# Hybrid decoder layer: the gate and up products of the first 1024 tokens carried out inside the attention stage

**Profile.** One profiled execution on the slowest core, in us unless ns is written; L12 is line 12 of the kernel. 1 busy time (PEld: TensorE's weight loads), 2 busy tenths in 40 slices (PEclk: granted clock), 3 DMA queues, 4 the chain that ended last, 5 costly groups with the idle time before them and its releaser, 6 DMA issues. The chain is left out here.

```text
span 2425.3 us, 56179 instructions; the slowest of 8 cores (2406.1 to 2425.3 us)
## 1 busy us (share of the span) xinstructions
PE 2161.2 (89%) x18611; PEld 1404.5 (58%) x18611; DVE 1164.7 (48%) x2713; ACT 1316.1 (54%) x2062; POOL 719.6 (30%) x617
## 2 busy tenths in 40 slices
PE   6799989867788888888888869999999999999998
PEld 1344444545555555555555537777777777777775
DVE  0375766367655535234331134555555555555554
ACT  1455555446578888888888913333333333333332
POOL 3276562045443423232221140111111111111111
PEclk9899999969899999999999979999999999999999
DMA  9743534253434423222110354011000011100000
GB/s 251 150 141 101 178 113 114 50 108 96 118 78 120 116 56 102 49 63 70 32 62 19 108 183 144 36 36 36 36 36 36 36 36 36 36 36 36 36 19 36
DMA packets 65121, 190.80 MB, mean 79 GB/s; under 512 B 10856, under 2 KB 36912, under 8 KB 61952
## 3 DMA queue, kind: packets, MB, share of 16 engines
q1 hardware_dynamic: 56688, 157.34, 19.9%
q0 software_dynamic: 8160, 29.86, 7.5%
HBM read 172.99 MB, written 61.64 MB: 97 GB/s over the span
## 5 line engine op out<-in xcount | busy, mean ns | idle before, releaser
L971 ACT ACTIVATE m_PT<-m_slot 128x1024 bf16<-128x1024 f32 (+2 forms) x768 | 723.2, 976 | 184.4 <-PE m_sum L905 63.5
L1312 ACT ACTIVATE f_A<-f_ring,pv 128x256 f32<-128x256 f32 x352 | 166.8, 474 | 569.0 <-PE f_ring L1267 568.8
L1337 DVE SCALAR_TENSOR_TENSOR f_t<-f_ring,pv,f_A 128x256 f32<-128x256 f32 x352 | 170.3, 484 | 455.3 <-ACT f_A L1312 455.2
L874 PE MATMUL m_slot<-m_qS,m_ksT 128*128 128x512 bf16 (+3 forms) x1152 | 332.2, 363 | 57.0 <-ACT m_PT L971 44.4
L905 PEld LDWEIGHTS m_sum<-w_V,m_PT 128*128 128x128 bf16 x5424 | 258.8, 99 | 157.3 <-issue 42.7
L905 PE MATMUL m_sum<-w_V,m_PT 128*128 128x65 bf16 x5424 | 290.6, 195 | 38.1 <-DVE m_tmp L1020 22.9
L1250 PE MATMUL f_down<-f_wf,f_act 128*128 128x512 bf16 x1152 | 302.2, 379 | 0.0
L1086 POOL TENSOR_TENSOR m_acc<-m_acc,m_tmp 128x256 f32<-128x256 f32 x128 | 92.7, 725 | 351.4 <-DVE m_tmp L1020 351.0
L1371 POOL TENSOR_TENSOR f_x1t<-f_x1t,f_tmpd 128x512 f32<-128x512 f32 x40 | 50.9, 1272 | 488.4 <-DVE f_tmpd L1330 488.4
L1339 DVE SCALAR_TENSOR_TENSOR f_t<-f_ring,pv,f_t 128x256 f32<-128x256 f32 x352 | 170.2, 484 | 37.1 <-DVE f_t L1337 0.5
L438 PE MATMUL p_big<-p_hT,wcr 128*128 128x512 bf16 x768 | 177.4, 381 | 0.0
(11 more groups left out here) (209 smaller groups left out, 3449.7 us busy)
## 6 DMA issues: line engine op xcount, KB each, us to landing
p_wr<-w_ada SPq DMA_DIRECT2D x8, 2304.0 KB, 10.8
w_ffn_scratch<-w_ffn POOLq DMA_DIRECT2D x22, 768.0 KB, 7.3
early<-x SPq DMA_DIRECT2D x32, 512.0 KB, 6.8
m_xr<-x SPq DMA_DIRECT2D x32, 512.0 KB, 9.4
out<-m_xr SPq DMA_DIRECT2D x32, 512.0 KB, 2.7
f_wf<-w_ffn_scratch SPq DMA_DIRECT2D x18, 768.0 KB, 23.7
f_x1t<-out SPq DMA_DIRECT2D x10, 1024.0 KB, 5.0
out<-f_x1t SPq DMA_DIRECT2D x10, 1024.0 KB, 4.2
```

Source lines behind the costliest of these rows:

```text
L874: m = E.matmul(out=o, lhsT=ksT[:, g, kt * 128:(kt + 1) * 128], rhs=qS[:, h, c0:c1], start=(i == 0), stop=not dg, skip_group_check=True)
L971: E.activation(out=PT[p % 3][:, 0:n], in_=slot[p % len(SLOTB)][:, 0:n], func=AF.Exp).then_inc(s_exp, 1)
L1312: E.activation(out=A0[k % 3][:], in_=ring[place["G", fb, c] % 4][:, 0:TBF], func=AF.Identity, scale=fw(0, c)).then_inc(s_A, 1)
L1337: E.scalar_tensor_tensor(out=tt[k % 3][:], in0=G[:, 1:TBF + 1], scalar=fw(1, c), in1=A0[k % 3][:], op0=ALU.mult, op1=ALU.add).then_inc(s_t ...
```

**Old kernel.**

| | us |
|---|---|
| median of 3 runs | 2427.49 (2424.14 to 2441.49) |
| the profiled execution | 2426.82 |
| its span in the trace (slowest core) | 2425.3 |
| PE / PEld busy | 2161.2 (89%) / 1404.5 (58%) |
| ACT / DVE / POOL busy | 1316.1 (54%) / 1164.7 (48%) / 719.6 (30%) |

**Computes.**

```python
attn = nsa_mixer(q, kc, vc, ks, vs, kw, vw, gates)     # 8 heads: compressed, selected, window branches
conv = gate_b * causal_dwconv(gate_c * xin, conv_mix_w[l])
mixed = concatenate([group_rms_norm(attn, ...), group_rms_norm(conv, ...)])
x = x + g1 * (mixed @ w_out[l])
h2 = rms_norm(x, norm2_g[l]) * (1.0 + sc2) + sh2
g_pre = causal_dwconv(h2 @ w_ffn_gate[l], conv_ffn_w[l])          # three taps over tokens
x = x + g2 * ((silu(g_pre) * (h2 @ w_ffn_up[l])) @ w_ffn_down[l])
```

**Patch.** For the first two 512-token blocks (NDB = 2) the norm, the transposes (H), the gate (G) and up (U) products and the activation move into attention, as fills. Their matmuls are 512 columns wide instead of 258 and 256. They are spread over the packs from window unit (3, 0) to selected unit (7, 5), at most about 1.7 fill matmuls per pack with the X steps counted in. Weights come back from DRAM chunk by chunk into three buffers; VectorE does the three taps and the products; ScalarE does a tanh in place of the SiLU, at least seven packs behind the gate product and the earlier up product where there is room; results go to a DRAM scratch. Sum banks are given out by the earliest free one instead of in turn. The feed-forward stage does 12 blocks in full and then, for the first 1024 tokens, the down product alone, from halves loaded from the scratch. The casts of the feed-forward weights to DRAM are issued in blocks 1 to 3 of attention.

```diff
+NDB = 2
+NM = NFB - 2 * NDB
...
+    seq = []
+    for b in range(NDB):
+        seq += [("H", b, j) for j in range(4)] + [("G", b, 0)]
+        for c in range(NFF):
+            seq += ([("G", b, c + 1)] if c + 1 < NFF else []) + [("U", b, c)]
+    lo_p, hi_p = first[at["W", 3, 0]], last[at["S", NTB - 1, 5]]
+    room = {}
+    for p in range(lo_p, hi_p):
+        busy = sum(min(hi, 8) - lo for f, lo, hi in before.get(p, []))
+        room[p] = max(0.0, 1.7 - busy) if len(packs[p]) == 2 else 0.0
+    total, parts = sum(room.values()), []
+    for k in seq:
+        f = len(fills)
+        fills.append(k + (0,))
+        if k[:2] == ("H", 0):
+            before.setdefault(first[at["S", 2, 3]] + 3 * k[2], []).append((f, 0, 8))
+        else:
+            parts += [(f, 0, 8, 2.0)] if k[0] == "H" else [(f, q, q + 1, 1.0) for q in range(8)]
+    need, done, got, i = sum(q[3] for q in parts), 0.0, 0.0, 0
+    for p in range(lo_p, hi_p):
+        got += room[p] * need / total
+        while i < len(parts) and done + parts[i][3] <= got + 1e-6:
+            before.setdefault(p, []).append(parts[i][:3])
+            done += parts[i][3]
+            i += 1
+    for f, lo, hi, _ in parts[i:]:
+        before.setdefault(hi_p, []).append((f, lo, hi))
...
+    def begin(key, p):
+        b = min(range(NSUM), key=lambda j: free_at[j])
+        assert holder[b] is None or holder[b] in ten, (key, p)
+        place[key], prev[key] = b, holder[b]
+        holder[b], free_at[b] = key, 1 << 30
...
+    act_s = dt("act_scratch", [2 * NDB, 128, NFF, TBF], "Internal", BF16)
...
+            tanh_at, sq2_at, pool_at = {}, {}, []
+            for b in range(NDB):
+                for s in range(4):
+                    sq2_at.setdefault(xdone[b] + 3 + 2 * s, []).append((b, s))
+                pool_at.append((xdone[b] + 12, b, None))
+                pool_at += [(xdone[b] + 13 + 3 * s, b, s) for s in range(4)]
+                for c in range(NFF):
+                    k = b * NFF + c
+                    q = min(max(end_of("G", b, c) + 7, end_of("U", (k - 2) // NFF, (k - 2) % NFF) + 7 if k > 1 else 0), end_of("U", b, c))
+                    assert q > end_of("G", b, c) and (k < 2 or q > end_of("U", (k - 2) // NFF, (k - 2) % NFF)), (b, c)
+                    tanh_at.setdefault(q, []).append(b * NFF + c)
...
-                mixc = [sb(f"mixc{i}", [128, 4, TB], BF16) for i in range(2)]
+                mixc = sb("mixc", [128, 4, TB], BF16)
+                xn2 = wcr[:].rearrange("p c n -> p (c n)")[:, 0:4096].rearrange("p (s d) -> p s d", s=4)
+                hT2 = wcr[:].rearrange("p c n -> p (c n)")[:, 4096:8192].rearrange("p (k t) -> p k t", k=8)
+                wst = [wcr[:].rearrange("p c n -> p (c n)")[:, 8192 + 2048 * i:10240 + 2048 * i] for i in range(2)] + [sb("wst2", [128, 2048], BF16)[:]]
+                tg = [hTf0[:].rearrange("p k t -> p (k t)")[:, 1024 * i:1024 * i + 1024].bitcast(F32) for i in range(2)]
+                th = [sb("th", [128, TB])[:], early[:, 3, 512:1024]]
+                ac = [sb(f"ac{i}", [128, TB], BF16) for i in range(2)]
...
+                            elif kind == "H":
+                                E.wait_ge(s_x2, 4 * (tb + 1))
+                                for kc in range(2):
+                                    for s in range(4):
+                                        m = E.transpose(out=o[:].bitcast(BF16)[:, kc * 512 + s * 128:kc * 512 + (s + 1) * 128],
+                                                        in_=xn2[:, s, (2 * i + kc) * 128:(2 * i + kc + 1) * 128], identity=ident_bf[:])
+                            elif kind in ("G", "U"):
+                                k = tb * NFF + i
+                                if lo == 0 and kind == "G":
+                                    E.wait_ge(s_ws[k % 3], 16 * (k // 3 + 1))
+                                    if i == 0:
+                                        E.wait_ge(s_rel, t_fill("H", tb, 3) + 1)
+                                for kc in range(lo, hi):
+                                    off = (1024 if kind == "U" else 0) + kc * 128
+                                    m = E.matmul(out=o[:], lhsT=wst[k % 3][:, off:off + 128], rhs=hT2[:, kc, :], start=(kc == 0), stop=(kc == 7),
+                                                 skip_group_check=True)
...
+                            for b, s in sq2_at.get(p, []):
+                                E.wait_ge(s_xadd, 2 * (4 * b + s) + 2)
+                                if b > 0:
+                                    E.wait_ge(s_rel, t_fill("H", b - 1, 3) + 1)
+                                    E.wait_ge(s_x2, 4 * b)
+                                E.activation(out=xn2[:, s, :], in_=xr[s][:], func=AF.Square, accum_out=ss2[:, s:s + 1]).then_inc(s_sq2, 1)
+                            for k in tanh_at.get(p, []):
+                                E.wait_ge(s_rel, t_fill("G", k // NFF, k % NFF) + 1)
+                                if k > 1:
+                                    E.wait_ge(s_rel, t_fill("U", (k - 2) // NFF, (k - 2) % NFF) + 1)
+                                E.activation(out=th[k % 2], in_=tg[k % 2], func=AF.Tanh, scale=0.5).then_inc(s_th, 1)
...
+                                elif kind == "H":
+                                    for q in range(2):
+                                        kc = 2 * j + q
+                                        d = E.tensor_scalar(out=hT2[:, kc, :], in0=src[:].bitcast(BF16)[:, q * 512:q * 512 + 512], scalar1=ab[:, 8 + kc:9 + kc],
+                                                            scalar2=mod[:, 8 + kc:9 + kc], op0=ALU.mult, op1=ALU.add)
+                                    d.then_inc(s_rel, 1)
+                                    if (tb, j) == (NDB - 1, 3):
+                                        E.wait_ge(s_rel, t + 1)
+                                        E.tensor_copy(out=hth[:], in_=hT2[:, :, TB - 2:TB])
+                                elif kind == "G":
+                                    k = tb * NFF + j
+                                    tk = tg[k % 2]
+                                    if k >= 2:
+                                        E.wait_ge(s_rel, t_fill("U", (k - 2) // NFF, (k - 2) % NFF) + 1)
+                                    E.tensor_scalar(out=tk, in0=src[:], scalar1=fw(2, j), scalar2=None, op0=ALU.mult).then_inc(*kd.up())
+                                    E.wait_ge(s_dve, kd.n)
+                                    E.scalar_tensor_tensor(out=tk[:, 1:TB], in0=src[:, 0:TB - 1], scalar=fw(1, j), in1=tk[:, 1:TB], op0=ALU.mult, op1=ALU.add).then_inc(*kd.up())
+                                    E.wait_ge(s_dve, kd.n)
+                                    if tb == 0:
+                                        E.scalar_tensor_tensor(out=tk[:, 2:TB], in0=src[:, 0:TB - 2], scalar=fw(0, j), in1=tk[:, 2:TB], op0=ALU.mult, op1=ALU.add).then_inc(*kd.up())
+                                        E.wait_ge(s_dve, kd.n)
+                                    else:
+                                        E.scalar_tensor_tensor(out=tk[:, 2:TB], in0=src[:, 0:TB - 2], scalar=fw(0, j), in1=tk[:, 2:TB], op0=ALU.mult, op1=ALU.add).then_inc(*kd.up())
+                                        E.scalar_tensor_tensor(out=tk[:, 0:2], in0=gh[:, j, :], scalar=fw(0, j), in1=tk[:, 0:2], op0=ALU.mult, op1=ALU.add).then_inc(*kd.up())
+                                        E.wait_ge(s_dve, kd.n)
+                                        E.scalar_tensor_tensor(out=tk[:, 0:1], in0=gh[:, j, 1:2], scalar=fw(1, j), in1=tk[:, 0:1], op0=ALU.mult, op1=ALU.add).then_inc(*kd.up())
+                                        E.wait_ge(s_dve, kd.n)
+                                    E.tensor_copy(out=gh[:, j, :], in_=src[:, TB - 2:TB]).then_inc(s_rel, 1)
+                                elif kind == "U":
+                                    k = tb * NFF + j
+                                    tk = tg[k % 2]
+                                    E.wait_ge(s_th, k + 1)
+                                    E.scalar_tensor_tensor(out=tk, in0=th[k % 2], scalar=1.0, in1=tk, op0=ALU.add, op1=ALU.mult).then_inc(*kd.up())
+                                    E.wait_ge(s_dve, kd.n)
+                                    if k >= 2:
+                                        E.wait_ge(s_as[k % 2], 16 * (k // 2))
+                                    E.scalar_tensor_tensor(out=ac[k % 2][:], in0=src[:], scalar=0.5, in1=tk, op0=ALU.mult, op1=ALU.mult).then_inc(s_rel, 1)
...
+                            while later_x2 and later_x2[0][0] <= tpack[t]:
+                                _, b, s = later_x2.pop(0)
+                                if s is None:
+                                    E.wait_ge(s_sq2, 4 * (b + 1))
+                                    E.tensor_scalar(out=rst2[:], in0=ss2[:], scalar1=1.0 / D, scalar2=EPS, op0=ALU.mult, op1=ALU.add).then_inc(*kp.up())
+                                    E.wait_ge(s_pool, kp.n)
```

(86 more changed lines are left out.)

137 lines of the change are left out of this document (86 added, 51 removed).

**After the run.** New time over old: 0.9886, so faster.

The changed kernel takes 0.9886 of the time of the kernel before, with a 95% interval from 0.9838 to 0.9934: it is faster by 1.1%, about 28 us (the two profiled executions are 26 us apart). Its profiled execution took 2401.17 us with spans of 2379.8 to 2399.6 us. Over all six executions the medians were 2453.79 us and 2434.49 us; three of the six after and two of the six before were lengthened because the cores of one die ran at a lower clock, and the ratio leaves these out.

What follows compares the result with a forecast made beforehand. It took TensorE to bound the feed-forward stage and ScalarE's exponential to pace attention: 2427 us, less 165 us given back, plus 85 us of attention growth (35 ScalarE, 35 coupling, 15 banks), makes 2347 us, range 2305 to 2395 us.

Steps and rivals of the forecast that it cites:

- The feed-forward stage: TensorE-bound stage after attention: four blocks fall from 61.9 to 19.4 us each, giving back 170 us, less 5 us.
- the allowance of 5 us for waits: In the feed-forward stage: some 5 us of the 170 us given back lost waiting on reloaded halves and drained banks.
- ScalarE's new work on the path: In attention: 44 tanh of about 0.6 us and 8 squares of about 1 us add an estimated 35 us.
- The coupling of two busy engines: In attention: TensorE and ScalarE, both near 93% busy with two score slots between them, wait more for each other: 35 us.
- one good pack: In attention: TensorE needs 0.43 us for scores plus 0.24 us for sums; 1.75 fills bring about 1.05 us, ScalarE's need.
- VectorE holding banks longer: In attention: VectorE gets 185 us more work, is 75 to 80% busy around 900 us, holds sum banks longer: 15 us.
- the way to a slower kernel: In attention: VectorE serves taps before sums, banks stay taken; 1.40 us per pack, 195 us growth, 2457 us; slower: chance 0.06.

**Why the prediction missed the size.**

The prediction was 2347 us, within 2305 to 2395 us, and 87% for faster by over 1%. The kernel is faster, but by 28 us and not by 80 us: the ratio is 0.9886 with an interval from 0.9838 to 0.9934.

**The main cause of the measured outcome.** The feed-forward stage gave back 173 us and attention took 148 us of it again. About half of attention's growth came because TensorE stood still for want of a sum bank and ran at half clock around these stands. Four sum banks take the products with V, the output projection and now the moved products, of which one is nearly always in progress and holds a bank. On core 7, from the place where the moved products begin to the last exponential, attention grew by 129.5 us. In that stretch TensorE's waits for VectorE to read a sum bank rose from 2 to 49 us, and running at 1.2 GHz cost 22 us more than before: together 69 of the 129.5 us, if every wait counts in full. With the kernel before and three sum banks in place of four, nothing else changed, the same waits rose to 35 us and attention grew by 69 us, 45 us of them in that stretch, with no work added. With one block moved instead of two the waits were 48 us and attention grew by 101 us, with two 49 us and 148 us. So this price doesn't go with the amount moved and falls due with the first block.

The rest, some 60 us on core 7, goes mainly with the moved work itself: the second block added 47 us to attention and brings 77 us of matmuls (352 of 0.215 us is 76 us, and the transposes), so only two fifths of them went into time that TensorE had free. What isn't shown is the share of three other things that the change brought: banks given out by the earliest free one instead of in turn, one buffer instead of two for the convolution's half of the projection's input, and the casts of weights in other blocks. No run has these without moved products; TensorE never waits for a load of that one buffer in the trace.

**The step of the prediction that failed.** It put 15 us on sum banks held longer and nothing on half clock. The traces show 47 us of added waits and 22 us of half clock in their place. For everything else in attention it had 70 us (35 for ScalarE, 35 for the coupling), where some 60 us are left in that stretch and 17 us came ahead of it (medians of the cores, 239 to 257 us).

**The feed-forward stage: right.** The prediction said that TensorE bounds it, that 42.5 us go with each of four blocks, and that about 5 us are lost to waits: 165 us in all. Measured from the last exponential to the end it was 1029 - 856 = 173 us. A full block takes 61.1 us in both kernels and not 61.9 us, a down-only block 19.2 us, so four blocks gave back 168 us. The other 5 us came at the ends of the stage: its first block takes 64.9 us instead of 68.8 us on core 7. TensorE is busy for 69.26 of 70 us in the down-only blocks, so the allowance of 5 us for waits wasn't needed.

**ScalarE's new work on the path, 35 us: wrong.** The tanh does take 0.62 us, as estimated. But ScalarE waits for TensorE in these packs, so the work falls mostly into its waits: with tanh and squares cut to 16 columns, some 25 us of ScalarE's work less, attention shortened by 7 us.

**The coupling of two busy engines, 35 us: not where the miss lies.** A pack is two banks of scores with one exponential. Most packs changed little: all that stayed under 1.6 us grew together by 43 us on core 7, while the long ones grew by 87 us. But the working was too simple. The prediction took the work of a pack from one good pack (0.67 us) and said that 1.75 moved or projection matmuls (fills) bring it to about 1.05 us. Over all packs the idle time of TensorE before was 161 of 664 us on one core, enough for the 154 us on paper. Only 46.5 us of it were used. A pack with two fill matmuls takes 1.11 us, while a pack with none or one took 1.02 to 1.10 us before (medians). The window blocks had no room for two: their packs took 1.16 us before with TensorE needing 0.9 us, it needs 1.27 us with the fills, more than the exponential's 1.02 us, and the last window block grew from 23 to 35 us. With the moved matmuls cut from 512 to 64 columns, 114 us of work less, attention shortened by just 35 us; TensorE still waited up to 5.5 us for a bank.

**VectorE holding banks longer, 15 us: the mechanism was right, the size was wrong, and the reason was a part only.** The prediction looked at VectorE's added load of 185 us, which would make it 75 to 80% busy around 900 us. The load measured is 172 us, and VectorE is 56% busy from 880 to 980 us. With its new passes cut to 64 columns, 95 us of its work less, attention shortened by 23 us, and stalls of 5.3 us remained. It is not only how much VectorE does that counts, but also that it is away for 6 us at a time, for the block selection and the normed heads, which it was before the change too: with four banks for sums and projection hardly anything waited for it (no wait of TensorE for VectorE over 0.7 us in that stretch), with one bank fewer TensorE stands still for up to 5.6 us. With the selection in four pieces, behind four successive reads, attention shortened by 19 us, 10 us of them where products are moved. The prediction named this chain as the way to a slower kernel, at 1.40 us per pack; it came at 1.30 us per pack (794 us for 611, against 664 us before), and still the kernel is faster, since the feed-forward stage gave back more.

**Half clock: not in the sum.** The granted clock of the stretch fell from 1.00 to 0.85 in a window block. From the first moved products to the last exponential core 7 has 65 us in all at 1.2 GHz in the changed kernel and 3 us before, in ten stretches, of which nine lie next to a stand of TensorE of 1.5 us or more; it costs 23.4 us, which is how much longer the matmuls in these stretches took, and 21.8 us more than before. The Trainium skill, in "TensorE: Matmul & The Clock Gate", section "HAM oscillation — how this bites in real kernels", describes waits that repeat and each time send the array back to half rate; there a wait for a DMA is the cause, here it is a wait for a sum bank. By that section the price is half of the time at half rate, an estimate of 32 us; the matmuls give 23.4 us, as TensorE stood still for part of that time.

**A smaller term ahead of the moved products: not in the sum.** Before window unit (3, 0), where they begin, core 7 became 15 us longer (243 to 258 us). In the first block GpSimd waits for the attention output weights for 15.8 us instead of 8.8 us, where four semaphores became one:

```profile
POOL m_wout L1072 <- DMA m_xr<-w_out: 8.8, 1, 8.8
```
```profile
POOL m_wout L1212 <- DMA m_xr<-w_out: 15.8, 1, 15.8
```

That this is the cause wasn't isolated by a run, and it can't be all of it: with the selection in four pieces 10 of the 17 us (medians) were gone. Late weights are a small part of the growth: TensorE waits for reloaded weights for only 7.0 us in two places.

**What to carry to other kernels.**

Idle time of an engine in a loop of short steps can't be summed up and filled: ask how long each wait is, what ends it, and which buffers the filler holds meanwhile. Spread thin, a filler holds a buffer all the time, so its first portion costs the most; here half of the move was a loss (0.6% slower) and the whole of it a gain of 1.1%. Before work is moved into such a loop, take one buffer away from the kernel as it is: this costs one line and shows how short the buffers are, here 69 us, of which 45 us in the part where work was to be moved. And break up the longest absence of the engine that frees the buffers: with the selection in four pieces attention shortened by 19 us. The Trainium skill, in "Perfetto Trace Analysis", section "Optimizing Scalar/DVE Operations", says of engines that aren't saturated but cause bubbles on others that breaking up instructions may let work be completed sooner; here a sequence of 20 instructions was broken up in the same way, and the trace agrees.

**What the runs showed of the hardware.**

I hadn't expected that stands of TensorE of 1.5 to 6 us, once or twice per block, would bring so much half clock with them: with three sum banks and no work added, 46 us of the stretch ran at 1.2 GHz against 2 us before (medians of the cores), for ten stands of 1.5 us and more that come to 33 us on core 7. A matmul of 512 columns held its distance of 0.215 us in every stage at full clock, in attention, in the full feed-forward blocks and in the down-only ones.
